# Attention heads that take turns in a hybrid decoder step, with merge weights re-read from a bf16 copy

### What is the reference?

```python
def stick_breaking(q, k, v, bias, q_pos, k_lo):
    z = einsum('bqhd,bkhd->bhqk', q, k) * HEAD_DIM ** -0.5 + bias     # 8 heads x 64
    mask = (s_idx[None, :] < q_pos[:, None]) & (s_idx[None, :] >= k_lo)
    log_beta = log_sigmoid(z)
    log_1m = where(mask, log_sigmoid(-z), 0.0)
    suffix = cumsum(log_1m, axis=3, reverse=True) - log_1m            # over the keys, from the last
    w = where(mask, exp(log_beta + suffix), 0.0)
    return einsum('bhqk,bkhd->bqhd', w, v)

h = rms_norm(x, norm_mix)
q, k, v, bg, cg, xc, ga, gb = split_projection(h, w_in)
o_att = stick_breaking(...)      # prompt: causal over the prompt; samples: over 8192 cached keys and values
y_conv = bg * short_conv(cg * xc)
m = sigmoid(ga) * (o_att @ w_att_out) + sigmoid(gb) * (y_conv @ w_conv_out)
x = x + m @ w_o
x = x + (silu(rms_norm(x) @ w_gate) * (rms_norm(x) @ w_up)) @ w_down
y = rms_norm(x, norm_final)
```

### Which lines change?

1. **Heads take turns.** The steps of heads 2hp and 2hp+1 alternate. `S_t` becomes two buffers, one per head of a pair, and `Sb` is indexed by the head; `att_ones(s)` reads the sum of slot s-2. The copy to `Sb` now waits for `tri(s)` where it waited for `tri(s-1)`. `av` runs in the odd head's slot only, for both heads: four matmuls whose outputs alternate between the two halves of bank 4. `odrain` copies 128 rows once per pair of heads.
2. **Merge weights.** The first chunk's 8 loads stay on POOL's queue; SP stores each loaded block to an internal bf16 tensor `wmb` ("wst"), and the 24 loads of the later chunks read it on SP's queue.
3. **Groups of values.** Slots with an even number take two, odd ones one.
4. **A free slot.** A gap stands ahead of the output groups of chunks 0 to 2.
5. Some tiles of the feed-forward layer's `aT` and `w_d` lie elsewhere, since `S_t` took 2 KB.

```diff
@@ build_program
+    wmb = nc.dram_tensor("wmb", [8, 128, 24, 128], BF16, kind="Internal").ap()
...
-        S_t = ATT.take([128, 512])
+        S_t = [ATT.take([128, 512]) for _ in range(2)]
...
-        aT = ([FA.take([128, HC], BF16) for _ in range(9)] + [FH.take([128, HC], BF16) for _ in range(3)]
-              + [FY.take([128, HC], BF16)] + [FO.take([128, HC], BF16) for _ in range(3)])
+        aT = [FA.take([128, HC], BF16) for _ in range(10)]
...
         for c in range(4):
-            for h in range(8):
+            for hp in range(4):
                 for i in range(4 * c + 3, 0, -2):
-                    steps.append((c, h, i))
+                    steps.append((c, 2 * hp, i))
+                    steps.append((c, 2 * hp + 1, i))
             steps.append((c, 8, -1))
...
                     out += [("g", "G", c, dm), ("g", "H", c, dm)]
+                    if c == 0:
+                        out += [("i", "wst", dm)]
...
+            if c < 3:
+                out += [("gap", 1)]
             for tl in range(4):
                 out += [("g", "O", c, tl, 0), ("g", "O", c, tl, 1)]
...
-            emit("av", s)
             if is_meta(s):
                 for hq in range(4):
                     whole("MV", c, hq)
-            elif last(s):
-                emit("odrain", s)
+            elif steps[s][1] % 2 == 1:
+                emit("av", s)
+                if last(s):
+                    emit("odrain", s)
             if dec[0][0] != "K":
                 sample_item(dec.pop(0))
-                if dec[0][0] == "V":
+                if dec[0][0] == "V" and s % 2 == 0:
                     sample_item(dec.pop(0))
...
+        def wm_landed(n):
+            if n < 8:
+                return wm_land[n % 3], 16 * (n // 3 + 1)
+            return wmb_land[n % 3], 16 * len(range(8 + (n - 8) % 3, n + 1, 3))
+
+        def wm_stores(n):
+            return wmb_out[n % 3], 16 * len(range(n % 3, n + 1, 3))
...
-            return Sfin[h] if last(s) else Sb[s % 2]
+            return Sfin[h] if last(s) else Sb[h % 2]
@@ pe_program
-                    pe.wait_ge(wm_land[n % 3], 16 * (n // 3 + 1))
+                    pe.wait_ge(*wm_landed(n))
...
-                pe.wait_ge(Sb_made, number["sum", s - 1])
+                pe.wait_ge(Sb_made, number["sum", s - (1 if is_meta(s) else 2)])
...
-                        pe.matmul(Z[:, a, tu:512], nones_b, sum_tile(s - 1)[:, tu:512], start=False, stop=True,
+                        pe.matmul(Z[:, a, tu:512], nones_b, sum_tile(s - 2)[:, tu:512], start=False, stop=True,
...
-                    if g >= 2:
-                        pe.wait_ge(oF_made, g - 1)
-                    pe.matmul(O, zeros_b, cb[:, 0:512], start=True, stop=False)
+                    if g >= 2:
+                        pe.wait_ge(oF_made, g // 2)
+                    for p0 in (0, 64):
+                        pe.matmul(PB[4][p0:p0 + 64, :], zeros_b, cb[:, 0:512], start=True, stop=False)
                 pe.wait_ge(wt_made, s + 1)
                 for a in range(2):
-                    ins = pe.matmul(O[:, t0:512], v_sb[:, i - a, h * 64:(h + 1) * 64], w_t[s % 2][:, a, t0:512], start=False,
-                                    stop=last(s) and a == 1)
-                ins.then_inc(av_done, 1)
+                    for r in (s - 1, s):
+                        hr, p0 = steps[r][1], head(r)[1]
+                        ins = pe.matmul(PB[4][p0:p0 + 64, t0:512], v_sb[:, i - a, hr * 64:(hr + 1) * 64],
+                                        w_t[r % 2][:, a, t0:512], start=False, stop=last(s) and a == 1)
+                        if a == 1:
+                            ins.then_inc(av_done, 1)
@@ dve_program
-                sp = sp_t[s % 2]
+                sp, S = sp_t[s % 2], S_t[steps[s][1] % 2]
...
                 elif s >= 1:
-                    dve.wait_ge(tri_done, s)
+                    dve.wait_ge(tri_done, s + 1)
...
-                    dve.tensor_copy(oF[p0:p0 + 64, hq, :], PB[4][p0:p0 + 64, :]).then_inc(oF_made, 1)
+                    dve.tensor_copy(oF[:, hq, :], PB[4]).then_inc(oF_made, 1)
@@ pool_program
-                elif kd == "wm":
-                    n = 8 * it[1] + it[2]
+                elif kd == "wm" and it[1] == 0:
+                    n = it[2]
...
                     if n >= 3:
-                        pool.wait_ge(*done("B", (n - 3) // 8, (n - 3) % 8))
+                        pool.wait_ge(*done("B", 0, n - 3))
+                        pool.wait_ge(*wm_stores(n - 3))
@@ sp_program
+                elif kd == "wst":
+                    n = it[1]
+                    sp.wait_ge(*wm_landed(n))
+                    sp.dma_start(out=wmb[n], in_=wm_t[n % 3]).then_inc(wmb_out[n % 3], 16)
+                elif kd == "wm" and it[1] >= 1:
+                    n = 8 * it[1] + it[2]
+                    if n < 11:
+                        sp.wait_ge(*wm_stores(n - 3))
+                    sp.wait_ge(*wm_stores(it[2]))
+                    sp.wait_ge(*done("B", (n - 3) // 8, (n - 3) % 8))
+                    sp.dma_start(out=wm_t[n % 3], in_=wmb[it[2]]).then_inc(wmb_land[n % 3], 16)
```

35 lines of the change are left out of this document (15 added, 20 removed).

### What did one profiled run look like?

The page is one execution under the profiler, slowest core; times in us unless marked ns, Lnnn a source line. Parts: engine busy times, 40 slices in busy tenths (PEclk is TensorE's granted clock), DMA queues, the critical chain, the costliest instruction groups (busy, mean ns, idle before and its releaser), DMA issues.

```text
span 1699.8 us, 22970 instructions; the slowest of 8 cores (1681.6 to 1699.8 us)
## 1 busy us (share of the span) xinstructions
PE 1391.7 (82%) x6723; PEld 562.2 (33%) x6852; DVE 936.9 (55%) x1521; ACT 700.2 (41%) x852; POOL 668.5 (39%) x540
## 2 busy tenths in 40 slices
PE   4989887877578688879666786688968799999998
PEld 2444332222122222323212231343423344444443
DVE  5755999987578797877534473432312244222122
ACT  3321656665476676766534462321101222211111
POOL 1001888885527677785745405121333100000000
PEclk9999999998798899989879797799979999999999
DMA  9522545447435565667788948945899844444121
GB/s 217 118 89 88 162 136 162 149 149 163 135 60 157 137 204 175 167 162 221 154 134 141 154 102 148 224 80 101 194 169 168 132 136 133 100 75 75 26 99 63
DMA packets 70316, 231.88 MB, mean 136 GB/s; under 512 B 8806, under 2 KB 9062, under 8 KB 65846
## 3 DMA queue, kind: packets, MB, share of 16 engines
q0 software_dynamic: 49104, 164.35, 47.4%
q1 hardware_dynamic: 21094, 66.07, 11.6%
HBM read 299.14 MB, written 28.45 MB: 193 GB/s over the span
## 4 chain that ended last, share of the span: by engine, by line
PE 53%; DMA 14%; DVE 13%; issue 10%; ACT 5%; POOL 2%; SPq 1%; DVEq 0%; ACTq 0%; POOLq 0%
PE ps L875 16%; PE ps L880 9%; PE ps L853 5%; DMA arena<-cache_v,arena 5%; PE ps L828 4%; DVE arena L1146 3%; DMA arena<-w_gu 3%; PE ps L948 3%; DMA arena<-cache_k,arena 2%; DVE arena L1148 2%; PE ps L856 2%; PE ps L972 2%; PE ps L913 2%; PE ps L814 2%; PE ps L936 2%
## 5 line engine op out<-in xcount | busy, mean ns | idle before, releaser
L1471 POOL TENSOR_TENSOR arena<-arena 128x1024 f32<-128x1024 f32 x128 | 302.5, 2363 | 138.9 <-DVE arena L1156 88.9
L875 PE MATMUL ps<-arena 128*128 128x512 bf16 (+1 forms) x1722 | 320.9, 340 | 15.4 <-DMA arena<-w_gu 13.4
L1041 ACT ACTIVATE arena<-ps,arena 128x1024 bf16<-128x1024 f32 (+1 forms) x160 | 164.3, 1027 | 234.2 <-PE ps L949 209.1
L853 PE MATMUL ps<-arena 128*128 128x512 bf16 x749 | 214.5, 434 | 25.2 <-DMA arena<-w_m 17.3
L1413 POOL DMA_INDIRECT arena<-cache_v,arena x128 | 123.7, 967 | 225.4 <-PE ps L840 139.2
L875 PEld LDWEIGHTS ps<-arena 128*128 128x128 bf16 x1760 | 147.2, 98 | 184.6 <-issue 25.5
L1015 ACT ACTIVATE arena<-ps,arena 128x1024 f32<-128x1024 f32 (+1 forms) x160 | 164.3, 1027 | 103.0 <-PE ps L917 51.6
L1349 DVE TENSOR_TENSOR arena<-ps,arena 128x512 bf16<-128x512 f32 (+1 forms) x110 | 62.6, 584 | 260.8 <-PE ps L875 249.7
L1113 ACT ACTIVATE arena<-ps 128x512 f32<-128x512 f32 (+1 forms) x110 | 56.3, 512 | 312.8 <-PE ps L875 309.9
L1163 DVE TENSOR_REDUCE arena<-arena 128x16 f32<-128x1024 f32 x128 | 155.4, 1214 | 23.2 <-POOL arena L1471 23.1
L880 PE MATMUL ps<-arena 128*128 128x512 bf16 (+1 forms) x732 | 162.2, 379 | 0.9 <-issue 0.2
(11 more groups left out here) (142 smaller groups left out, 1611.4 us busy)
## 6 DMA issues: line engine op xcount, KB each, us to landing
arena<-w_m POOLq DMA_DIRECT2D x32, 768.0 KB
arena<-w_gu POOLq DMA_DIRECT2D x22, 1024.0 KB
arena<-x SPq DMA_DIRECT2D x32, 512.0 KB, 11.1
arena<-x1s SPq DMA_DIRECT2D x32, 512.0 KB, 6.9
x1s<-arena SPq DMA_DIRECT2D x16, 512.0 KB, 4.0
y<-arena SPq DMA_DIRECT2D x16, 512.0 KB, 3.0
arena<-w_d POOLq DMA_DIRECT2D x22, 256.0 KB
kp<-arena SPq DMA_DIRECT2D x16, 256.0 KB
```

The source lines that it names most:

```text
L853: return pe.matmul(out, w[:, off + n, :], rhs[:, n, :], start=st, stop=sp_)
L875: return pe.matmul(out[:, 0:nn], w[:, 0 if kd == "fg" else 1, n, (f % 2) * 128:(f % 2) * 128 + 128], h2[:, n, c0:c0 + nn], start=st, stop=sp_)
L1041: act.activation(w_t[s % 2][:, :, cols(s):512], pz(s)[:, :, cols(s):512], AF.Exp, bias=sbb[:, h:h + 1]).then_inc(wt_made, 1)
L1471: pool.tensor_tensor(k3, k3, qb_t.unsqueeze(1).broadcast_to([128, TK, 512]), ALU.mult).then_inc(k_multiplied, 1)
```

### How long did it take before?

| What | us |
|---|---|
| three runs | 1711.73, 1712.31, 1712.28 |
| median | 1712.28 |
| the profiled execution | 1701.46 |
| span of its slowest core (2) | 1699.8 |
| PE busy in that span | 1391.7 (82%) |
| DVE, ACT, POOL busy | 936.9, 700.2, 668.5 |

### What did the forecast say?

DMA was taken to bound two full stages, and a POOL and DVE ring or PE the earlier slots. The terms sum to -47 us, from 1701.46 to 1654, plus 10.8 to the median: 1665 us, range 1650 to 1680.

### Did it help?

Change in run time: -2.9%.

| | before | after |
|---|---|---|
| median of the runs, us | 1712.01 | 1663.78 |
| the same without 1686.36, us | 1712.01 | 1663.07 |
| the profiled execution, us | 1701.46 | 1663.07 |
| span of its slowest core, us | 1699.8 (core 2) | 1661.2 (core 1) |

The changed kernel takes 0.9708 of the time before, 95% interval 0.968 to 0.9736: 48 us less by the medians, 38.4 us less between the two profiled executions.

A forecast was written before the change was run, and what follows sets the result against it.

The forecast's parts named there:

- 1, values, -32: Attention slots with values of the first two samples: three groups in two slots, DMA setting the pace, -32 us.
- 2, last slots, -12: Last slots of the attention: the second pair's value groups no longer start there, -12 us.
- 3, moved behind, +31: Behind 1219 us, where DMA was full: nine moved value groups, 18 gathers, run almost uncovered, +31 us.
- 4, last merge, -12: Last merge, 1052 to 1219 us: half-length loads off POOL's queue and two value groups fewer, -12 us.
- 5, free slot, -8: Chunks 0 and 1, ahead of the outputs: the free slot saves PE's wait for `madd`, -8 us.
- 6, values of the prompt, -6: Some 24 fourth-chunk slots where PE sets the pace: four matmuls with alternating rows take about 0.6 us, -6 us.
- 7, turns on DVE, -4: First two chunks: 8 dropped output copies on the 4.1 us ring of POOL and DVE, -4 us; older sum 0.
- 8, keys -5, stores +1: Fourth chunk: merge loads leave the queue of gathered keys, -5 us; third chunk: 8 stores, +1 us.
- the slots with values hardly get shorter: Rival, slots with values: they give -10 us instead of -32, total 1687 us; chance 0.2.
- the copy's new wait: Rival, half of 128 slots with keys: copy to `Sb` becomes the pace, +32 us, 1697 us; chance 0.1.
- slower: Rival, slots with values and stage behind: moved groups cost more than they free, +15 us, 1727 us; chance 0.07.
- More is freed: Rival, slots where sigmoids and outputs disturb the ring: PE's `Sb` waits count, another 30 us, 1635 us; chance 0.1.

The follow-up runs named there:

- experiment 9: The kernel before plus the heads' turns alone (no bf16 copy, no free slot, two value groups in every slot): 1688.48 us, ratio 0.9865 to the kernel before.
- experiment 2: The changed kernel without the bf16 copy, all 32 merge loads float32 on POOL's queue, nothing stored: 1691.82 us, ratio 0.9885 to the kernel before.
- experiment 3: The changed kernel with two groups of values in every slot again: 1662.41 us, ratio 0.9751 to the kernel before.
- experiment 5: The changed kernel with the 24 bf16 loads on POOL's queue instead of SP's: 1675.68 us, ratio 0.9801 to the kernel before.
- experiment 7: The changed kernel with PE's wait for the newest sum put back, still reading the older sum: 1669.36 us, ratio 0.9751 to the kernel before.
- experiment 8: The changed kernel with each head pair's output copied in two 64-row halves, 32 copies instead of 16: 1670.46 us, ratio 0.9747 to the kernel before.
- experiment 6: The changed kernel with the four av matmuls ordered two per head, neighbours writing the same rows: 1666.36 us, ratio 0.9751 to the kernel before.

### Why was the prediction right, and where not?

The time, 1663.78 us against 1665, and the main mechanism (DMA-bound slots shortened by smaller loads and by spreading, with the moved groups paid for behind) hold; the attention ends 56 us earlier. The sum did not hold as it was meant: it was made on the profiled execution, -47 us, and between the two profiled executions there are -38.4. The total came out because the 10.8 us by which the first profiled execution lay below its median were carried over, and the changed kernel's lies only 0.7 below. To that extent the hit is luck. By the medians the change is -48.

Which stages hold those 10 us in an ordinary run of the kernel before, no profile here shows. There is a hint: the profile of experiment 9 lies within 1 us of its own median, and from slot 135 to the end its stages are as long as in the profile of before, within 1 us. If the turns change nothing there, the missing time lies ahead of slot 135. So it stays open whether the sum is 9 us too large or the profiled execution of before was that much short in the stages that the change touches.

The agreement also hides terms that were off and cancel. Undone one at a time, the turns are worth 19 us or more (priced at 10), the free slot 14 (8), the spreading with all that it moves nothing (13), and the stores cost the third chunk up to 11 (1).

- **1, values, -32:** the stage gave -27.5 with DMA at 0.94. Its cause was only half right: 14 us are there without the copy (experiment 2), the other 13 come with the smaller loads, which I had counted inside the 121 us of DMA work but told as a gain of the rate. Taking the rate back alone costs 20 us in this stage.
- **2, last slots, -12:** -11.8. At 33.6 us for 7 slots, 4.8 a slot.
- **3, moved behind, +31:** +32.2, 1.8 us for each of 18 gathers, uncovered as said. The stage takes 178 us, a little more than the 165 to 175 that I gave as the sign, since my 138 us left out its first 7; the chain of waits there is half gathers of values, the longest one 25.25 us:

```profile
1166.74 25.25 DMA arena<-cache_v,arena
1192.00 0.14 issue
1192.13 0.61 PE ps L854 x2
```

- **1 to 3 together** were to bring -13 and are worth nothing by experiment 3 (-32 there, +30 here). What the rate seemed to win here is the copy's gain.
- **4, last merge, -12:** -13.8, all from the copy, none from fewer groups. The copy as a whole is worth 27 us by stages, the largest part of the change. No wait for `w_m` is left behind the attention. The one of the third chunk stays, as said, but it has company: 8.2 us in one wait became 17.3 us in three. Experiment 5 measures 11 us for the queue alone, 9 of them in the merge: on POOL's queue a load is issued behind whatever POOL waits for. By the Trainium skill, "DMA: Bandwidth & Descriptors", section "Issuing engines are not separate DMA queues", starting DMAs from several engines saves only the sequencer's time for starting them. The measurement goes against that here, as the wait ahead of a load is no cost of starting it.
- **5, free slot, -8:** 12.5 to 14 us when taken out, at the end of my range (-14). The wait at L870 in chunks 0 and 1 is smaller but not gone (2.89 and 2.10 us), so that sign is half missed. The mis-sized term is the third chunk, where the free slot takes back 7 us of what the copy costs, a place that I hadn't looked at.
- **6, values of the prompt, -6:** four in 0.62 us, as said, and 4 to 11 us by what is left over in experiments 7 and 8. That they need alternating rows was wrong (experiment 6): two groups of one head side by side run just as fast, so what lets them overlap isn't the order within the four.
- **7, turns on DVE, -4:** the copies are worth 6.4, of it 3.6 where I had put 4. The older sum, priced at 0, is worth 5 to 8 us in chunks 2 and 3. That is the step that failed: I took the ring of POOL and DVE as the pace of nearly all slots, but in a slot with 9 or 10 filling matmuls PE is as long as the ring (4.3 us against 4.1 in the earlier trace rows), and then, as I read it, both a wait and a copy count. The new wait of the copy to `Sb` costs nothing: the beat is still 4.1 us.
- **8, keys -5, stores +1:** slots 99 to 134 gain 3.6 us by the copy. The stores are the other mis-sized term: the copy costs the third chunk 4.1 us net, and 11 without the free slot. POOL's longest wait for keys has grown there, and this row is what the price of a store should have been read against:

```profile
442.06 2.34 POOL L1487 TENSOR_TENSOR arena<-arena 128x1024 f32<-128x1024 f32 x1 [29.47 <-DMA arena<-cache_k,arena]
```

It was 23.8 us at the longest before. The longest such wait, as the median over the eight cores, is 22.9 to 23.5 us in the three versions without the copy (before, experiments 2 and 9) and 28.1 to 31.0 us in all eleven with it, so that some 6 of the 11 us stand in this one wait. The first stores are issued inside it (from 413 us on), ahead of any wait of POOL for a store; that it is their transfers which delay the keys fits this, but isn't measured by itself.

Taken singly, each part as it was undone, the copy is worth 27 us by stages, the turns 19, the free slot 14, the rate nothing that can be told: about 60 where all together give 37 (66 and 49 by the medians). They help each other: the table of experiment 9 shows it for the third chunk.

Of the rivals, "the slots with values hardly get shorter", "the copy's new wait" and "slower" are out by the rows above. "More is freed" was to bring 30 us by PE's waits for `Sb`; the waits went, and 5 to 8 us came of them. "Nothing changes" is out by the result.

### What carries over to other kernels?

A stage in which the DMA engines are full is shortened by fewer bytes or by work taken out of it, and what is taken out costs as much again if it lands in another full one (experiment 3). A weight that is read again and again is worth storing once in the type in which it is used (27 us here for 24 loads, about 16 by their size and 11 by the queue). Work that waits for transfers belongs where the DMA share is low and PE has its own work; look for such a stretch right ahead of the full one, and stop when the full one would get a hole at its end (two groups gave 16 us, three gave 10). A wait on an engine that is as long as the ring beside it is not free; price it by the slots in which that engine has most to do, and undo each part by itself, for the stages tell where time went but not which part brought it. And hold a profiled execution against the median of the runs before you add up from it: here it was 10.8 us short, as much as a whole step.

### What did the runs show of the hardware?

- A load that turns float32 into bf16 on its way cost the DMA engines 4.4 us for 128x3072 values (106 us for 24), the same block from bf16 2.0 us (65 us for 32 transfers). The queue's own count of bytes is that of what is written (164.35 - 145.47 = 18.9 MB for 24 blocks, 0.79 MB each), so it doesn't show the bytes read. The page's line for HBM does: its reads fell by the same 18.9 MB when 24 blocks came as bf16 instead of float32, which is what halving the reads gives. The queue is the smaller part of the difference: with the bf16 loads on POOL's queue (experiment 5), q0 took 0.453 x 1679.6 = 761 us, 61 more than after for 24 loads, 2.6 us each. Whether it is the bytes read or the turning into bf16 that costs, no run here parts. HBM before and after, then q0 of experiment 5:

```profile
HBM read 299.14 MB, written 28.45 MB: 193 GB/s over the span
HBM read 280.27 MB, written 34.74 MB: 190 GB/s over the span
q0 software_dynamic: 49104, 164.35, 45.3%
```

- Four matmuls of 64 output rows and 512 columns, two on each half of a bank, took 0.62 us with the halves alternating and 0.62 us with the two of a half adjacent (experiment 6). Two on one half took 0.62 us too.
- Waits of 72.5 us on PE where there had been 9.6 us cost 5 to 8 us; a sum of waits is no measure of what they are worth.
